# RMS norms of a two-layer diffusion backbone: the squares of the residual rows taken by GpSimd instead of ScalarE

### What is the reference?

```python
D_MODEL = 1024; BATCH = 8; SEQ = 2048; DEPTH = 2; CTX_LEN = 256; D_FF = 2816

def rmsnorm(x, g):
    xf = x.astype(jnp.float32)
    y = xf * lax.rsqrt(jnp.mean(xf * xf, axis=-1, keepdims=True) + NORM_EPS)
    return (y * g.astype(jnp.float32)).astype(x.dtype)

def modulate(h, shift, scale):
    return h * (1.0 + scale[:, None, :]) + shift[:, None, :]

# token_mixers: four branches (attention, short conv, Fourier, pooling), gated and summed
    g = jax.nn.sigmoid(z[..., OFF_G:].reshape(b, n, N_BRANCHES, D_MODEL))
    y = g[:, :, 0] * o_attn + g[:, :, 1] * o_sc + g[:, :, 2] * o_f + g[:, :, 3] * o_p
    return y @ w_out

# reference, latent stream (the context goes the same way, its layer 1 only as far as keys and values)
    for l in range(DEPTH):
        ...
        hl = modulate(rmsnorm(lat, norm1[l]), m_lat[:, 0], m_lat[:, 1])
        zl = hl @ w_in[l]
        ...
        lat = lat + m_lat[:, 2][:, None, :] * token_mixers(zl, kl, vl, *mixer_params, rope, (kc, vc))
        hf = modulate(rmsnorm(lat, norm2[l]), m_lat[:, 3], m_lat[:, 4])
        lat = lat + m_lat[:, 5][:, None, :] * conv_ffn(hf, w_up[l], w_conv_ffn[l], w_down[l])
    ...
    return rmsnorm(lat, final_norm)
```

### What was edited?

The function that takes the squares moves from ScalarE's program to GpSimd's. `activation` with `Square` becomes `tensor_tensor` of the chunk with itself; the semaphore that it raises becomes GpSimd's. Its waits, its two buffers and its place in the list of steps stay, so that GpSimd now runs the squares between its sums, copies and weight loads, in the order of the steps.

```diff
@@ scalar_program
-            def sq(l, which, t, p):
-                W = TILE_W[t]
-                for k in (2 * p, 2 * p + 1):
...
-                    e.activation(out=square(l, which, t, k), in_=resid(t, k),
-                                 func=AF.Square).then_inc(*tick(act_wrote, *key))
@@ pool_program
+            def sq(l, which, t, p):
+                W = TILE_W[t]
+                for k in (2 * p, 2 * p + 1):
+                    if which == 0 and l == 0:
+                        w.wait_ge(*at("x_out", t, k))
+                    elif which == 1:
+                        w.wait_ge(*at("out_add", l, 2, t, k))
+                        w.wait_ge(*at("out_mm", l, 1, 4, 7))
+                    else:
+                        w.wait_ge(*at("down_add", l - 1 if which == 0 else l, NGRP - 1, t, k))
+                    key = ("sq", l, which, t, k)
+                    s, before = sums.claim(key, ("sq_mm", l, which, t, k))
+                    for ev in before:
+                        w.wait_ge(*at(*ev))
+                    e.tensor_tensor(square(l, which, t, k), resid(t, k), resid(t, k),
+                                    ALU.mult).then_inc(*tick(pool_wrote, *key))
```

More of the change, by code:

```diff
@@ L1276, in fin @@
                              func=AF.Identity).then_inc(*tick(act_wrote, "fin_out", t, k))
-            do = dict(x_in=x_in_, cond=cond, sq=sq, norm=norm, head=head, turn=turn, v=v, f=f, xcs=xcs_, dft0=dft0, dft=dft, sc=sc, xp=xp_,
+            do = dict(x_in=x_in_, cond=cond, norm=norm, head=head, turn=turn, v=v, f=f, xcs=xcs_, dft0=dft0, dft=dft, sc=sc, xp=xp_,
                       band=band, pm=pm, values=values, gate=gate, up=up, conv=conv, fin=fin)
@@ L1659, in down @@
                     win(l + 1, 1)
-            do = dict(mod=mod, head=head, turn=turn, backward=backward, fetch_in=fetch_in, fetch=fetch, fetch_out=fetch_out,
+            do = dict(mod=mod, sq=sq, head=head, turn=turn, backward=backward, fetch_in=fetch_in, fetch=fetch, fetch_out=fetch_out,
                       gate=gate, down=down,
```

### What did one profiled run look like?

One profiled execution on the slowest core, in us unless ns is written; L12 is line 12 of the kernel. 1 busy time (PEld: TensorE's weight loads), 2 busy tenths in 40 slices (PEclk: granted clock), 3 DMA queues, 4 the chain that ended last, 5 costly groups with the idle time before them and its releaser, 6 DMA issues.

```text
span 3109.7 us, 44807 instructions; the slowest of 8 cores (3100.7 to 3109.7 us)
## 1 busy us (share of the span) xinstructions
PE 2745.0 (88%) x14275; PEld 1248.4 (40%) x14275; DVE 1735.1 (56%) x2717; ACT 1624.3 (52%) x2546; POOL 420.3 (14%) x469
## 2 busy tenths in 40 slices
PE   3678799999998589999995888999999858999996
PEld 2445233245453244444442452223444323444443
DVE  1424543435353579988874243333344357998863
ACT  3525799932213365555643258998222226555654
POOL 0001201033432100000000111000433310000000
PEclk8889899999999899999998899999999988999997
DMA  9021566310211121221100412000212212221102
GB/s 218 28 65 39 89 95 94 51 29 19 47 21 29 34 48 22 36 40 21 38 15 4 88 47 51 1 1 1 46 29 36 32 34 52 38 42 28 28 8 109
DMA packets 43170, 136.34 MB, mean 44 GB/s; under 512 B 4416, under 2 KB 5184, under 8 KB 41920
## 3 DMA queue, kind: packets, MB, share of 16 engines
q0 software_dynamic: 27360, 95.56, 18.5%
q1 hardware_dynamic: 15584, 37.91, 3.9%
HBM read 220.62 MB, written 8.39 MB: 74 GB/s over the span
## 4 chain that ended last, share of the span: by engine, by line
PE 77%; DVE 9%; ACT 5%; issue 4%; DMA 3%; POOL 1%; DVEq 0%; ACTq 0%; SPq 0%; POOLq 0%
PE ps L807 37%; PE ps L982 10%; PE ps L1046 9%; PE ps L966 7%; PE ps L1010 4%; PE ps L1023 3%; DMA big<-x 2%; DVE tmp L1323 2%; ACT area L1095 2%; PE ps L802 1%; DVE hT L1326 1%; DVE tmp L1486 1%; POOL tmp L1582 1%; PE ps L923 1%; PE ps L902 1%
## 5 line engine op out<-in xcount | busy, mean ns | idle before, releaser
L807 PE MATMUL ps<-hT,ring 128*128 128x512 bf16 (+1 forms) x6272 | 1378.2, 371 | 2.9 <-DVE latT L1515 2.5
L807 PEld LDWEIGHTS ps<-hT,ring 128*128 128x128 bf16 x6272 | 616.9, 99 | 669.5 <-issue 33.4
L1224 ACT ACTIVATE area<-ps 128x1024 bf16<-128x1024 f32 (+1 forms) x584 | 538.4, 1105 | 26.2 <-PE ps L966 17.9
L1234 ACT ACTIVATE tb<-ps 128x512 bf16<-128x512 f32 (+1 forms) x288 | 165.0, 574 | 611.3 <-PE ps L807 585.0
L1461 DVE TENSOR_TENSOR tmp<-ps,tb 128x512 f32<-128x512 f32 (+1 forms) x288 | 190.3, 661 | 454.0 <-ACT tb L1234 236.0
L1243 ACT ACTIVATE pbuf<-ps 128x512 bf16<-128x512 f32 (+1 forms) x396 | 224.3, 570 | 355.6 <-PE ps L807 355.2
L982 PE MATMUL ps<-area 128*128 128x512 bf16 (+1 forms) x1168 | 356.5, 387 | 6.5 <-DVE big L1443 5.2
L1493 DVE SCALAR_TENSOR_TENSOR tmp<-pbuf,smalls_sb,tmp 128x512 bf16<-128x512 bf16 (+2 forms) x378 | 272.9, 722 | 41.1 <-DVE tmp L1486 2.3
L1486 DVE SCALAR_TENSOR_TENSOR tmp<-pbuf,smalls_sb,tmp 128x512 bf16<-128x512 bf16 (+2 forms) x378 | 270.9, 717 | 37.3 <-ACT tmp L1259 36.2
L1627 POOL TENSOR_TENSOR tmp<-tmp 128x512 f32<-128x512 f32 (+1 forms) x144 | 173.8, 1207 | 754.6 <-DVE tmp L1461 754.2
L1515 DVE SCALAR_TENSOR_TENSOR latT<-ps,modT,latT 128x512 f32<-128x512 f32 x320 | 223.5, 743 | 55.3 <-PE ps L1046 51.0
(11 more groups left out here) (118 smaller groups left out, 2303.3 us busy)
## 6 DMA issues: line engine op xcount, KB each, us to landing
ring<-wmod POOLq DMA_DIRECT2D x48, 512.0 KB, 6.3
ring<-win POOLq DMA_DIRECT2D x48, 512.0 KB, 8.2
ring<-wup POOLq DMA_DIRECT2D x42, 512.0 KB, 5.4
area<-rope SPq DMA_DIRECT2D x40, 256.0 KB, 2.7
big<-x SPq DMA_DIRECT2D x4, 2048.0 KB, 31.0
area<-dftl SPq DMA_DIRECT2D x32, 256.0 KB, 2.6
area<-wdn POOLq DMA_DIRECT2D x8, 1024.0 KB, 9.6
out<-hT SPq DMA_DIRECT2D x4, 2048.0 KB, 6.8
```

The lines of the kernel that those rows point to most:

```text
L807: ins = e.matmul(banks[b][:, 0:TILE_W[t]], weight_cols(key, half)[:, k, :], hT[:, k, cols(t)], start=k == 0, stop=k == 7)
L1224: e.activation(out=prob((l, pi))[:, :, 0:W], in_=ps[:, b:b + 2, 0:W], func=AF.Exp, scale=0.125).then_inc(*tick(act_wrote, "exp", l, pi))
```

### How fast was the old version?

| what | before |
|---|---|
| median of 3 runs | 3113.72 us |
| profiled execution | 3111.22 us, span 3109.7 us |
| TensorE matmul busy | 2745.0 us (88%) |
| ScalarE busy | 1624.3 us (52%) |
| VectorE busy | 1735.1 us (56%) |
| GpSimd busy | 420.3 us (14%) |
| chain that ended last | PE 77%, DVE 9%, ACT 5%, issue 4%, DMA 3%, POOL 1% |
| stretch 840 to 1010 us | of 170 us: PE 155.20, DVE 75.60, ACT 43.71, POOL 55.64 |

### What was expected?

TensorE was taken to bound the kernel. The second norms' 99 us and 8 us for the other squares made 107 us on 3113.7 us, about 3220 us; range 3178 to 3262 us.

### Did it help?

Slower: a run takes 2.0% more time than it did.

The changed kernel takes 3181.11 us (median of 4 runs, 3169.53 to 3263.11) against 3115.0 us before in the same runs: a ratio of 1.0202, with a 95% interval of 1.0134 to 1.027. It is slower, by 1.3 to 2.7%. In some executions the cores of one die or both have a lower granted clock; comparisons leave those out, so the kernel with the sums put last rests on one execution of six (its trace is read on its undisturbed die) and the one with the squares ahead on two of four. The profiled executions are 3111.22 us before and 3169.92 us after, a difference of 58.7 us, and that is what the traces can explain.

What follows compares the result with a forecast made beforehand.

Steps and rivals of the forecast that it cites:

- Slower, by the queue's order in the second norms: Second norms: each pair of squares waits behind GpSimd's gate sum, delaying TensorE's next gate; 99 us in all, slower 0.90.
- The pair was priced at GpSimd's sum: Second norms: a GpSimd square taken as long as its 512-column elementwise instruction, 1.27 us, so 2.54 us a pair.
- the clock was named as a risk: New gaps on TensorE: if its granted clock falls there, the time is more than about 3220 us; no size given.
- A tile of 512 columns: Second norms: next gate about 4.1 us later after three gates, first pair about 1.5 us, about 13.8 us a tile.
- the six such tiles beside gates: Second norms: six latent tiles, three in each layer, meet gates and lose 83 us.
- the context tile: Second norms: this tile, with shorter squares, adds about 8 us.
- the two last tiles, beside up projections: Second norms: the last tile of each layer, beside up projections, adds about 4 us.
- relieving ScalarE brings next to nothing: Where the change acts, ScalarE has room, so taking squares off it gains next to nothing.
- the other 112 squares lose 8 us: Squares beside down projections, entry matmuls or input loads: mostly hidden, 8 us lost at the start and in the tail.
- The rival: Second norms: sums finish early, squares hide behind branch matmuls, only the tail's show; about 3125 us; within 2% 0.09.

### Why was the prediction half right?

The main cause of the measured time is the order of GpSimd's queue in the second norms. There a pair of squares stands behind a sum of the gates that needs the end of TensorE's own step, so TensorE stops in every such step until sum and squares are done. It costs 90.7 us in the two stretches with second norms. Shown by: with the squares issued ahead of those sums, on the same engine and of the same length, the kernel took 3063.55 us where it had taken about 3170; and with the squares on ScalarE, made to wait for the same sums, it took 3194.07 us against 3112.39 us, without any work moved.

- **Slower, by the queue's order in the second norms (99 us forecast).** Right in mechanism and nearly in size: 90.7 us measured. That the size came so near is partly luck, for errors in it nearly cancelled. The pair was priced at GpSimd's sum, 2 x 1.27 us; measured, a pair is done in 2.04 us. And the clock was named as a risk but not put into the sum: after a gap of 3.7 us the eight gate matmuls took 3.62 us instead of 1.89 us at a granted clock of 0.50, the lower level of 1.2 GHz. A tile of 512 columns was forecast 13.8 us longer; in one tile the four pairs went from 11.92 to 25.06 us, 13.1 us more. Summed by the traces from the first pair's to the fourth pair's ones-matmul, the six such tiles beside gates took 77.9 us more (83 forecast), the context tile 12.1 us more (8 forecast), and the two last tiles, beside up projections, 2.3 us less (a loss of 8 forecast).
- **That relieving ScalarE brings next to nothing, and that the other 112 squares lose 8 us.** This step failed. The stretches with these squares gained 10.5, 7.6 and 13.9 us, 32.0 us in all, so the term is off by 40 us. The whole was forecast at 107 us, and the traces differ by 58.7 us; of the 48 us between them 40 are this term and 8 the second norms. The forecast of 3220 us is too high against the median of 3181.11 us, and the profiled execution, 3169.92 us, lies below the range of 3178 to 3262 us. The prediction asked whether ScalarE was loaded, where the place in its queue counted. On ScalarE the squares stood behind evictions that wait for TensorE's running matmuls (2.34 us idle, then the squares). On GpSimd nothing that waits for running matmuls stands between these squares: around the first norms only a memset and the issue of one small load, in the tail nothing. In layer 1's first norms TensorE's wait for squares fell from 8.7 to 0.6 us, in the final norm from 10.8 to 2.0 us. At the start it fell from 19.4 to 14.1 us, half of what that stretch gained; the other half was not traced to a cause. With only these 112 squares on GpSimd the kernel took 3076.02 us against 3115.39 us; with all squares on ScalarE but these issued one group of steps earlier it took 3066.4 us against 3112.39 us, with ScalarE's busy time unchanged. So the place in the queue is enough for the gain, and less work on ScalarE is not needed for it.
- **The rival, squares hidden behind matmuls at about 3125 us.** It did not come about as the kernel was ordered: the first ones-matmul of a pair came 3.74 us after TensorE had become free. With GpSimd's sums put behind the squares most of each pair was hidden, and the time, 3063.55 us, was then below the kernel before.

The Trainium skill, in "PSUM — Partial Sum Buffer", section "Engine vs sequencer instructions", calls the queues of ScalarE, VectorE and GpSimd strict FIFO: what was issued first runs first. The trace agrees: the squares at 1003.13 us started as the sum ended, after GpSimd had been idle 4.02 us ahead of that sum. The loss and the gain both come from such an order.

What is not settled: how the 90.7 us split exactly between waiting and clock. In the two stretches the waits for squares grew by 67.7 us and TensorE's busy time by 34.9 us, 102.6 us together, and which other idle time shrank by the rest was not traced. The squares placed ahead on ScalarE gained 45 us, the 112 squares on GpSimd 39 us; the traces put this difference at the start (612.6 against 616.2 us up to the first branch matmul, where TensorE waited 4.6 against 13.7 us for squares) and in the last stretch (453.9 against 456.0 us). That GpSimd's longer squares are the reason was not tried.

### What carries over to other kernels?

When work moves to another engine, read first what stands ahead of it in that engine's program and what that waits for; the length of the instruction comes second. Pairs of squares of 2.04 us cost this kernel nothing when they were issued ahead of the sum (3063.55 us, below the 3112.39 us before), and 13.1 us a tile behind a sum that needs the step's own matmuls. Where operands are long ready, issue the work ahead of any instruction that waits for the bottleneck: this was worth 45 us on ScalarE, without moving anything.

### What had not been expected of the hardware

GpSimd's product of a 512-column float32 row with itself, written as bf16, took 1.04 us (median of 160), while its sum of two different rows of that size took 1.27 us in the same trace, with a bf16 or a float32 result. VectorE's addition that writes `hT` (L1309, L1326 before) had a mean of 520 ns on 512 columns against 492 ns before, while its median stayed at 486 ns. Of its 152 instructions 27 overlap a square on GpSimd; 10 of these took 0.61 to 1.41 us, and none of the other 125 took over 0.6 us (before, one of 152 did). So an addition is at times held up beside a square, but the cost is small: 3.5 us over the 128 additions on 512 columns, and it is there as well, with a mean of 521 ns, in the kernel that took 3063.55 us.
